# A hybrid encoder layer on one core: constant products in the waits of its scan, and values turned to rows in the feature stage

## The edit

The values are turned to token rows once, in the feature stage: behind each of the slots 1 to 10 TensorE transposes four 128x128 blocks of them, VectorE copies the result, and SyncE stores it to a new DRAM tensor `vtok` (1280 x 512). The store of the mixed features leaves the values out. The scan loads `tokv` straight from `vtok`, by eight transfers a step in place of two, and turns two operands a direction in place of three. TensorE also computes products of constants (`occupy`) that nobody reads: three before level 1, one before each further level and three before the second half, ten a step. In the feature stage a drain of VectorE and its semaphore go, and the last norm uses older semaphores again.

```diff
+    vtok = nc.dram_tensor("vtok", (NT, RW), F32).ap()
...
-                pool.dma_start(feat[0:3 * RT].rearrange("t p n -> p t n"), zt[:, 0:3 * RT, :]).then_inc(z_stored, 16)
+                pool.dma_start(feat[0:2 * RT].rearrange("t p n -> p t n"), zt[:, 0:2 * RT, :]).then_inc(z_stored, 16)
...
+        turned_v = [zpad[:, b, 0:RW] for b in range(2)]
+        vt_stored = [sem(f"vt_stored{b}") for b in range(2)]
+        V_TILE = {t + 1: t for t in range(NTT)}
...
+        def ring_place(i, j):
+            return 3 * i + sum(1 for k in V_TILE if k < i) + j
...
-                    sp.wait_ge(row_full, i + 1)
+                    sp.wait_ge(row_read, ring_place(i, 2) + 1)
                     sp.dma_start(feat[ROW_TILE[what] + f], rowbuf[:, i % NRB]).then_inc(row_stored[i % NRB], 16)
+                    if i in V_TILE:
+                        t = V_TILE[i]
+                        sp.wait_ge(row_read, ring_place(i, 3) + 1)
+                        sp.dma_start(vtok[t * P:(t + 1) * P, :], turned_v[t % 2]).then_inc(vt_stored[t % 2], 16)
...
+                def turn_values(i):
+                    q = ring_place(i, 3)
+                    pe.wait_ge(row_read, q - 1)
+                    for f in range(RT):
+                        ins = pe.transpose(bank(6 + q % 2)[:, f * P:(f + 1) * P],
+                                           zt[:, 2 * RT + f, V_TILE[i] * P:(V_TILE[i] + 1) * P], ident[:, :])
+                    ins.then_inc(row_psum, 1)
...
                 for i in range(NSLOT):
                     row(i)
                     low_rank(i)
+                    if i in V_TILE:
+                        turn_values(i)
...
-                    v.drain().then_inc(row_full, 1)
+                    if i in V_TILE:
+                        t, q = V_TILE[i], ring_place(i, 3)
+                        v.wait_ge(row_psum, q + 1)
+                        if t >= 2:
+                            v.wait_ge(vt_stored[t % 2], 16 * (t // 2))
+                        v.tensor_copy(turned_v[t % 2].rearrange("p (h f k) -> p f h k", h=2, k=C),
+                                      bank(6 + q % 2).rearrange("p (f h k) -> p f h k", h=2, k=C)).then_inc(row_read, 1)
...
-        NTOK = 3
+        NTOK = 2
...
-        TOKENS = {0: ((0, 0), (1, 0)), 1: ((0, 1),), 2: ((1, 1),), 3: ((0, 2),), 4: ((1, 2),)}
+        TOKENS = {0: ((0, 0), (1, 0)), 2: ((0, 1),), 3: ((1, 1),)}
...
-                            sp.wait_ge(tok_psum[d], NTOK * (g - 1) + 2)
-                        sp.dma_start(flat(vb[d]).rearrange("p (a b) -> p a b", b=2 * C),
-                                     feat[F_V:F_V + RT, :, first:first + 2 * C].rearrange("t p n -> p t n")
-                                     ).then_inc(vb_in[d], 16)
+                            sp.wait_ge(y_psum[d], 2 * g)
+                        for h in range(2):
+                            for c in range(2):
+                                sp.dma_start(flat(tokv[d][h * C:(h + 1) * C, c * RT:(c + 1) * RT]),
+                                             vtok[first + c * C:first + (c + 1) * C, h * RT * C:(h + 1) * RT * C]
+                                             ).then_inc(tokv_in[d], 16)
...
+                idle_w = lvl[:, 0, 0, :].bitcast(F16)
+                idle_x = flat(lvl[:, 1, 0:4, :]).bitcast(F16)
+
+                def occupy(out, n):
+                    for _ in range(n):
+                        pe.matmul(out, idle_w, idle_x, start=True, stop=True)
...
                     for l in range(1, NL + 1):
+                        if l == 1:
+                            occupy(at_bank(0, 0, 0, 512), 3)
+                        else:
+                            pe.wait_ge(masks_ready[0], 2 * g + 2)
+                            occupy(at_bank(0, 3, 0, 512), 1)
                         for d in range(2):
                             pe.wait_ge(inv_ready[d], NL * g + l)
...
                     for c in range(2):
+                        if c == 1:
+                            occupy(at_bank(0, 0, 0, 512), 3)
                         for d in range(2):
                             pe.wait_ge(state_ready[d], 2 * g + c + 1)
                             if c == 0:
                                 pe.wait_ge(tok_read[d], NTOK * (g + 1))
+                                pe.wait_ge(tokv_in[d], 64 * g + 64)
```

More of the change, by code:

```diff
@@ L417, in build @@
         row_read = sem("row_read")
-        row_full = sem("row_full")
         row_stored = [sem(f"row_stored{b}") for b in range(NRB)]
@@ L431, in build @@
         Z_LORA, Z_GATE = 3 * RT, 3 * RT + 1
+        assert max(V_TILE) < NSLOT
+        def ring_place(i, j):
+            return 3 * i + sum(1 for k in V_TILE if k < i) + j
         with nc.Block() as block:
@@ L450, in _ @@
                     sp.wait_ge(set_stored[b], 16 * (NSLOT // 2))
+                    sp.wait_ge(vt_stored[b], 16 * (NTT // 2))
             @block.gpsimd
@@ L469, in row @@
                     for j, (o, c) in enumerate(CHUNKS):
-                        q = 3 * i + j
+                        q = ring_place(i, j)
                         if q >= 2:
@@ L784, in build @@
         o2 += 2 * W
-        vb = [at(o2 + d * W, NI, C) for d in range(2)]
-        o2 += 2 * W
         bm = [at(o2 + d * 2 * W, NI, 2, C) for d in range(2)]
@@ L816, in build @@
         cin_free = [sem(f"cin_free{d}") for d in range(2)]
-        vb_in = [sem(f"vb_in{d}") for d in range(2)]
+        tokv_in = [sem(f"tokv_in{d}") for d in range(2)]
         zeroed = sem("zeroed")
@@ L924, in tokens @@
                             pe.wait_ge(tok_read[dt], NTOK * g + q)
-                        if q == 1:
-                            pe.wait_ge(vb_in[dt], 16 * g + 16)
-                        x = (bt, vb, kt)[q][dt]
+                        x = (bt, kt)[q][dt]
                         for i in range(NI):
@@ L967, in step @@
                                 heads(at_bank(d, 3, f), ar[d][par][:, i, 0], state[d][:, f], stop=False)
-                                ins = heads(at_bank(d, 3, f), km[d][:, i, 0], tokv[d][:, i], start=False)
+                                ins = heads(at_bank(d, 3, f), km[d][:, i, 0],
+                                            tokv[d][:, RT * place(d, c) + f], start=False)
                             ins.then_inc(g_psum[d], 1)
@@ L979, in step @@
                                 i = 2 * f + place(d, c)
+                                j = RT * place(d, c) + f
                                 heads(at_bank(d, 1, f), state[d][:, f], ar[d][par][:, i, 1], stop=False)
-                                heads(at_bank(d, 1, f), tokv[d][:, i], km[d][:, i, 1], start=False, stop=False)
+                                heads(at_bank(d, 1, f), tokv[d][:, j], km[d][:, i, 1], start=False, stop=False)
                                 if f == 0:
@@ L985, in step @@
                                 heads(at_bank(d, 2, f), tokb[d][:, i], gu[d][:, f], stop=False)
-                                ins = heads(at_bank(d, 2, f), tokk[d][:, i], tokv[d][:, i], start=False)
+                                ins = heads(at_bank(d, 2, f), tokk[d][:, i], tokv[d][:, j], start=False)
                             ins.then_inc(y_psum[d], 1)
@@ L1007, in keep_tokens @@
                         act.wait_ge(tok_psum[dt], NTOK * g + q + 1)
-                        act.copy(flat((tokb, tokv, tokk)[q][dt]), bank(4 * dt + 1)).then_inc(tok_read[dt], 1)
+                        act.copy(flat((tokb, tokk)[q][dt]), bank(4 * dt + 1)).then_inc(tok_read[dt], 1)
                 def step(g):
@@ L1867, in build @@
               (x6_in[1], 16 * (NTT // 2)), (xf_in, 0)]
-        rmsf = sem("rmsf")
-        yf_ready = sem("yf_ready")
         out_stored = sem("out_stored")
@@ L1880, in _ @@
                 for t in range(NTT):
-                    sp.wait_ge(yf_ready, t + 1)
+                    sp.wait_ge(h6_ready, NTT + t + 1)
                     sp.dma_start(out[t * P:(t + 1) * P, :], xf[:, t]).then_inc(out_stored, 16)
@@ L1891, in _ @@
                     act.activation(small[:, 16 + t:17 + t], small[:, t:t + 1], ACT.Sqrt,
-                                   bias=cst[:, 0:1], scale=1.0 / D).then_inc(rmsf, 1)
+                                   bias=cst[:, 0:1], scale=1.0 / D).then_inc(rms6_ready, 1)
             @block.vector
@@ L1897, in _ @@
                 for t in range(NTT):
-                    v.wait_ge(rmsf, t + 1)
+                    v.wait_ge(rms6_ready, NTT + t + 1)
                     v.reciprocal(small[:, 32 + t:33 + t], small[:, 16 + t:17 + t])
@@ L1901, in _ @@
                     v.scalar_tensor_tensor(xf[:, t], xf[:, t], small[:, 32 + t:33 + t], gf,
-                                           ALU.mult, ALU.mult).then_inc(yf_ready, 1)
+                                           ALU.mult, ALU.mult).then_inc(h6_ready, 1)
 def masks():
```

## The computation

```python
def wkv7_scan(r, w, k, v, a, b, reverse):
    ...
    def step(S, inp):
        r_t, w_t, k_t, v_t, a_t, b_t = inp
        Sa = jnp.einsum('bhij,bhj->bhi', S, a_t)
        S = S * w_t[:, :, None, :] + Sa[..., None] * b_t[:, :, None, :] + v_t[..., None] * k_t[:, :, None, :]
        y = jnp.einsum('bhij,bhj->bhi', S, r_t)
        return S, y
    ...

def rwkv7_mix(z, mu, w0, w2, a0, a2, g2, k_k, k_a, r_k, lnx_w, lnx_b):
    ...
    z = z + mu[0] * (prev - z) + mu[1] * (nxt - z)
    r, k, v, xw_f, xw_b, xa_f, xa_b, xg = jnp.split(z, RWKV_SPLITS, axis=-1)
    ...
    for d, (xw, xa, rev) in enumerate(((xw_f, xa_f, False), (xw_b, xa_b, True))):
        ...
        ys.append(wkv7_scan(hd(r), hd(decay), hd(kd), hd(v), -kk, kk * hd(iclr).astype(jnp.float32), rev))
    y = ys[0] + ys[1]
    ...

def trunk(x, norm1_g, w_in, ...):
    ...
        x = x + jnp.concatenate([oa, orw], axis=-1) @ w_out[l]
        x = x + expert_choice_ffn(rmsnorm(x, norm2_g[l]), w_router[l], w_gate[l], w_up[l], w_down[l])
    return rmsnorm(x, final_g)
```

## Where the time went without the edit

| | before |
|---|---|
| time, median of 3 runs | 2838.01 us (2832.88 to 2839.45) |
| profiled execution: time / span | 2848.39 us / 2846.6 us |
| mean granted TensorE clock, share of full speed | 0.945 |
| TensorE busy in the span | 2606.9 us (92%) |
| VectorE / ScalarE busy | 1950.8 us (69%) / 1377.4 us (48%) |
| feature stage in the trace, from 394.6 us | last store issued at 465.8 us |
| scan in the trace, first to last product | 709.3 to 1235 us |

### Its profile

The page is one execution under the profiler, slowest core; times in us unless marked ns, Lnnn a source line. Parts: engine busy times, 40 slices in busy tenths (PEclk is TensorE's granted clock), DMA queues, the critical chain, the costliest instruction groups (busy, mean ns, idle before and its releaser), DMA issues. The chain is left out here.

```text
span 2846.6 us, 84281 instructions
## 1 busy us (share of the span) xinstructions
PE 2606.9 (92%) x36312; PEld 2071.5 (73%) x36312; DVE 1950.8 (69%) x3211; ACT 1377.4 (48%) x2119; POOL 298.1 (10%) x243
## 2 busy tenths in 40 slices
PE   5999997995999999988919999999999999999993
PEld 3455563664999999974518888888888888888881
DVE  4244124876777767642269888888988888889882
ACT  3211124775222222221226667766676666666762
POOL 0000000001311312312100111000101010000100
PEclk9999988998999999889959999999999999999997
DMA  3112217001312213044329999999999999999974
GB/s 122 46 37 102 88 40 281 1 1 49 85 52 75 65 48 85 11 159 163 111 82 337 328 327 327 321 319 344 324 320 330 328 323 322 318 347 321 320 271 165
DMA packets 287505, 547.44 MB, mean 192 GB/s; under 512 B 13312, under 2 KB 99072, under 8 KB 287200
## 3 DMA queue, kind: packets, MB, share of 16 engines
q1 hardware_dynamic: 279504, 513.88, 51.7%
q0 software_dynamic: 7696, 28.84, 4.1%
HBM read 490.24 MB, written 52.43 MB: 191 GB/s over the span
## 5 line engine op out<-in xcount | busy, mean ns | idle before, releaser
L1767 DVE SCALAR_TENSOR_TENSOR arena<-arena 128x1024 f16<-128x1024 f32 x768 | 898.5, 1220 | 44.2 <-ACT arena L1712 41.7
L1664 PE MATMUL ps<-arena 128*128 128x160 f16 x12288 | 855.4, 233 | 4.1 <-DVE arena L1776 3.1
L1664 PEld LDWEIGHTS ps<-arena 128*128 128x128 f16 x12288 | 852.0, 98 | 7.6 <-DVE arena L1776 3.2
L1712 ACT ACTIVATE arena<-arena 128x1024 f16<-128x1024 f32 x768 | 760.3, 1050 | 90.8 <-PE ps L1692 90.4
L911 PE MATMUL ps<-arena 64*64 64x32 f32 (+2 forms) x11520 | 449.8, 231 | 29.7 <-DVEq L1072 21.6
L911 PEld LDWEIGHTS ps<-arena 64*64 64x64 f32 x11520 | 430.9, 143 | 34.2 <-DVEq L1072 21.8
L1682 PE MATMUL ps<-arena 128*128 128x512 f16 x1536 | 342.6, 379 | 0.0
L387 PE MATMUL ps<-arena 128*128 128x512 f16 (+1 forms) x1584 | 285.7, 344 | 0.7 <-ACT arena L236 0.7
L1682 PEld LDWEIGHTS ps<-arena 128*128 128x128 f16 x1536 | 144.9, 98 | 177.1 <-DVE arena L1767 6.3
L387 PEld LDWEIGHTS ps<-arena 128*128 128x128 f16 x1584 | 154.9, 98 | 131.7 <-ACT arena L236 1.2
L1733 ACT ACTIVATE arena<-ps 128x160 f32<-128x160 f32 x256 | 77.6, 303 | 253.1 <-PE ps L1664 252.9
(11 more groups left out here) (228 smaller groups left out, 2716.6 us busy)
## 6 DMA issues: line engine op xcount, KB each, us to landing
arena<-w_gate SPq DMA_DIRECT2D x128, 1024.0 KB, 6.6
arena<-w_up SPq DMA_DIRECT2D x128, 1024.0 KB, 6.8
arena<-w_down SPq DMA_DIRECT2D x128, 1024.0 KB, 6.7
arena<-feat SPq DMA_DIRECT2D x120, 256.0 KB, 4.7
arena<-w_in SPq DMA_DIRECT2D x21, 512.0 KB, 4.0
arena<-tokens SPq DMA_DIRECT2D x20, 512.0 KB, 4.2
feat<-arena SPq DMA_DIRECT2D x8, 1024.0 KB, 5.1
feat<-arena POOLq DMA_DIRECT2D x1, 7680.0 KB, 22.8
```

The source lines that it names most:

```text
L1664: ins = pe.matmul(ps[:, o:o + SLOTS], part(4 * c + 2 * w + k // 4, pw) [:, k % 4, f * P:(f + 1) * P], xT2[:, px, k], start=(k == 0 and i = ...
L1712: act.activation(split[k % SPLIT][:, q * PW:(q + 1) * PW], ring[k % RING][:, q * PW:(q + 1) * PW], ACT.Copy, scale=W_SCALE).then_inc(w_hi, 1)
L1767: v.scalar_tensor_tensor(split[k % SPLIT][:, WCH + q * PW:WCH + (q + 1) * PW], ring[k % RING][:, q * PW:(q + 1) * PW], W_SCALE, split[k % ...
```

## Forecast, written ahead of the run

The prediction took the scan to be bound by TensorE, busy nearly without a break and alternating with short VectorE steps. Clock regained, -25 us, plus feature stage, +7, made 18 us less: 2820 us, range 2807 to 2848.

## Timing with the edit

The kernel now needs 2.0% more time.

| | before | after |
|---|---|---|
| time, median | 2837.84 us (4 runs) | 2893.07 us (4 runs, 2891.76 to 2896.07) |
| ratio, 95% interval | | 1.0198 [1.0163, 1.0234] |
| profiled execution: time / span | 2848.39 / 2846.6 us | 2894.24 / 2892.6 us |
| mean granted TensorE clock | 0.945 | 0.936 |
| loads for the scan's first step issued at | 688.34 us | 691.36 us |

The change costs 55 us in the timed runs and 46.0 us between the two profiles; the profiled execution of before was over 10 us above its median. Of the 46.0 us, 3.6 come ahead of the first step, 42.3 in the scan and nothing behind it. (A step is counted here from the first read of its pair products.)

A forecast was written before the change was run, and what follows sets the result against it.

The forecast's parts named there:

- some 25 of the 30 us that half clock costs: Scan: unread products in TensorE's waits hold the clock in most steps, giving back some 25 of 30 us.
- The strongest way to the other side: Scan: gaps behind levels 1 and 4 let the clock fall; 2845 us or more; slower by over 0.2%: 0.24.
- let most of their time cancel against the removed turns: Scan: removing the values' turning saves about 2 us in all, which the added products take back.
- a few tenths of a microsecond for each that stands behind turned keys: Scan waits already filled by turned keys: each unread product there may add a few tenths of a microsecond.
- The 30 us: Scan before: five long steps at 5.4 us and two at 1.5 us put half clock's cost at about 30 us.
- Seven microseconds: Feature stage: ten more stores of 256 KB, 2.6 MB, need about 7 us at the full DMA rate.
- The mechanism: Feature stage: from 425 to 465 us transfers take all the DMA there is, 388 GB/s in one stretch.
- the scan's new loads cost nothing: Scan: the new loads come far ahead of their use and cost nothing.

The follow-up runs named there:

- run 2838: Not a run number: the median run of the kernel before, nothing changed, 2837.84 us (4 runs).

## Afterwards

### Why the prediction was wrong

It was wrong in the direction: it forecast 2820 us, 18 us less than before, and the kernel took 2893 us, 55 us more.

**The main cause.** The change takes the value turns out of the scan, and with them the work that kept TensorE busy behind level 1, the first of the five levels of the triangular inverse in every step. One unread product of 0.39 us stands in their place; in eight of the ten steps 0.40 us stay idle, and 1.6 us later another 0.44 us, in the wait for GpSimd's masks. (In the other two, pauses of 0.56 and 0.12 us, and of 0.23 and 0.44 us, stand near there.) After them the granted clock falls to half in all ten steps, for 143 us of the scan against 75 us before. With four products there instead of one, and nothing else altered, the clock stood at half for 3.4 us of the scan and the kernel took 2832.96 us: that one wait is worth 60 us. The change without any unread product took 2893.43 us, and the kernel before with the ten products 2835.37 us, so it is the missing turns, not the products, that make the kernel slower.

**The failed step.** The prediction said that the products hold the clock in most steps and give back some 25 of the 30 us that half clock costs. In place of these 25 us less, the scan took 42.3 us more between the two profiles. The falls were gone where three products were placed, ahead of level 1. But it put at nothing, in its sum, what one product leaves open behind level 1. The row that would have told it was in the trace of before: the value turns behind level 1 took 1.13 us and filled the time from the end of one level to the start of the next; one product takes 0.39 us.

**The strongest way to the other side was named but priced too low.** It said that removing the turns opens gaps behind levels 1 and 4, and that then only the feature stage's cost would be left, 2845 us or more. Behind level 4 the one product left next to no pause, 0.05 us; behind level 1 the gap did more than undo the gain. The old wait of 0.64 us ahead of level 1 was followed by a long fall in five of the nine steps that have it, the new pauses by a fall in all ten steps, in six of 17.1 us instead of 13.6. Shared out over the two profiles: an undisturbed step took 49.35 us before and 50.18 us in the change with four products behind level 1, which stands here for the change itself. Falls then cost 64 us after and 30 us before, which makes 34; the longer undisturbed step adds 0.83 x 10, or 8; the later start adds 3.6. That makes the 46 us between the two spans. It shares them out and is no test, since the cost of the falls is what the steps take beyond an undisturbed one.

**The products were not free.** The prediction let most of their time cancel against the removed turns and allowed a few tenths of a microsecond for each that stands behind turned keys. A few tenths was right for one of them, 0.45 us by the traces, but none of it stood in the sum. An undisturbed step took 49.35 us before; with the change's products and four behind level 1 it took 50.18 us, and 49.6 with no product before levels 3 and 4, where turned keys already fill the wait, and four before level 5. In the kernel before with all ten products the step took 50.86 us; the clock held there in every step, and the 15 us in ten steps ate the gain (2835.37 against 2838.12 us). So the 25 us would not have come even if no wait had opened.

**The clock's price was read from one profile.** The profiled execution of before took 2848.4 us and the median run 2838. The 30 us were read from a slow execution, and for the median run less was at stake: with the ten products alone added to the kernel before, the clock held, the steps cost 15 us more and the median fell by 2.7, which puts it at about 18 us, an estimate from these numbers. That falls make up the 10 us is argued, not shown. For it speaks that among 25 runs of before the slower ones mostly have the lower mean clock (2826.55 us at 0.953, 2846.01 us at 0.943); against it, that runs with the profiled execution's 0.945 took 2839.7 to 2842.5 us. The ten runs with the products alone lie within 1.7 us of each other, those of before within 20 us. But the ten with turns put back into the change, whose profile shows no fall in the scan either, spread over 13 us.

**The feature stage cost less than forecast.** Seven microseconds were said, from ten added stores at the full rate of the DMA. The next block's first load was issued 5.5 us later (477.1 against 471.6 us), the scan's first loads 3.0 us later, and the scan began 3.6 us later. The mechanism held: the stage's transfers run at 384 GB/s in a stretch of it, against 388 before, and ScalarE's waits for stores grew from 12.2 to 18.0 us. But not all of the time was full before, as the prediction had it: from 445 to 450 us 327 GB/s were moved, and 379 after. Where the rest of the 5.5 us went by the start of the scan stays open. That the scan's new loads cost nothing held too: behind the first step no wait of VectorE or TensorE ends with one of them.

### What to carry to other kernels

Work that looks free to remove, because TensorE does it while it would wait for another engine, may be what holds its clock: before taking it out, look at what is left idle at that place, and at the next wait close behind it. Filling is a matter of each wait's length: the same product that is too little in one wait is pure delay in another, so size it by the idle time in the trace. A profile is of one execution, and the median run can be some 10 us away from it, as here; so a price read from a profile needs that much room in a forecast.

### What the runs showed of the hardware that was not expected

A TensorE that is 92% busy over a run, as it was here before and after, can still lose its clock to short pauses. In the change, pauses of 0.40 and 0.44 us, 1.6 us apart, in eight steps, and of 0.56 and 0.12 or 0.23 and 0.44 us in the other two, were followed by 1.2 GHz for 6.8 to 17.1 us in ten of ten steps; with the first one closed and the second at 0.27 us, one short fall of 3.4 us was left in ten steps.

The length of a pause alone does not decide. At the end of a single pause of 0.57 us began a fall of 20.5 us, in the change with four products before levels 2 and 5. Single ones of 1.35 and 1.45 us, in the change with turns put back, were followed by none. In the kernel before, the same wait of 0.64 us ahead of level 1 was followed by a long fall in five of the nine steps that have it and by none there in the others. What tells these cases apart the runs do not show.

The Trainium skill ("TensorE: Matmul & The Clock Gate", section "A second HAM failure mode: psum-queue depth-cycling") describes a kernel whose brief idles between groups of matmuls make the clock swing between its two levels. The trace of the change agrees, with its falls behind pauses of 0.40 and 0.44 us.

A long fall cost less than half of its length. A step with 13.6 us at half clock was 5.5 us longer before, one with 17.1 us was 7.6 us longer after, and one with 20.5 us, in the change with four products before levels 2 and 5, 9.5 us longer. That TensorE waits for VectorE and ScalarE in part of that time anyway is the likely reason, not shown. The short fall of 3.4 us in the change with four products behind level 1 cost 1.9 us, in a step that had another pause of 0.16 us.
